# Respreading the late casts of expert weights in a hybrid decoder layer

## What was changed

`pool_late_casts` issues the same casts in the same order, behind other events. Behind tiles 2 to 10 of the first of the two projections nothing changes (18 casts). Then one cast stands behind each query block from 0 on, no longer from 11 on (53 casts, 42 before). Three casts stand behind each of the tiles 0 to 11 of the last projection (36), where four stood behind each of the tiles 2 to 13 (47 casts were left for them). No cast is left for the end.

```diff
-            for g in range(11, 53):
+            for g in range(0, 53):
                 pool.wait_ge(*at("p_q", g))
                 pool_cast(1)
-            for tt in range(2, 14):
+            for tt in range(12):
                 pool.wait_ge(*at("p_pj", 2, tt, 3))
-                pool_cast(4)
-            pool_cast(len(jobs))
+                pool_cast(3)
+            assert job[0] == len(jobs)
```

## The program it belongs to

```python
hn = _rmsnorm(h, norm_xattn_g[l])
mem_n = _rmsnorm(mem, norm_mem_g[l])
h = h + _memory_xattn(hn, mem_n, xattn_w_q[l], xattn_w_kv[l], xattn_w_o[l])
hn = _rmsnorm(h, norm_ffn_g[l])
# top-1 of 4 groups, then top-2 of its 4 experts
for e in range(MOE_EXPERTS):                       # 16
    hid = jax.nn.silu(t @ w_gate[e]) * (t @ w_up[e])   # 2048 -> 512
    out = out + gates[:, e:e + 1] * (hid @ w_down[e])  # 512 -> 2048
return _rmsnorm(h + out, norm_final_g)
```

## The kernel as it stood

| | |
|---|---|
| median of 3 runs | 3242.38 us (3238.55 to 3257.81) |
| the profiled execution's own time | 3249.88 us |
| its span (slowest core, core 5) | 3248.3 us |
| spans of all cores | 3188.6 to 3248.3 us |
| PE (TensorE) busy | 2651.1 us, 82% |
| DVE (VectorE) busy | 1532.7 us, 47% |
| ACT (ScalarE) busy | 1307.5 us, 40% |
| POOL (GpSimd) busy | 883.6 us, 27% |
| DMA moved | 535.88 MB, mean 165 GB/s |

### One profiled run, no edit

The page is one execution under the profiler, slowest core; times in us unless marked ns, Lnnn a source line. Parts: engine busy times, 40 slices in busy tenths (PEclk is TensorE's granted clock), DMA queues, the critical chain, the costliest instruction groups (busy, mean ns, idle before and its releaser), DMA issues.

```text
span 3248.3 us, 69615 instructions; the slowest of 8 cores (3188.6 to 3248.3 us)
## 1 busy us (share of the span) xinstructions
PE 2651.1 (82%) x25764; PEld 1389.1 (43%) x25764; DVE 1532.7 (47%) x2484; ACT 1307.5 (40%) x2639; POOL 883.6 (27%) x1102
## 2 busy tenths in 40 slices
PE   2678989999988967667999999979950888888786
PEld 2334444444544435445444455445530444344343
DVE  4515556666666654445343333233444344444444
ACT  4424455555555534344222222233320344444444
POOL 0012231232243352221000011000003365555555
PEclk9989999999999988887999999989975899999898
DMA  8587658766756559985798299559999566777774
GB/s 216 125 134 123 114 92 134 117 107 120 133 113 123 109 95 146 162 142 123 194 198 259 52 109 110 175 129 203 207 179 173 187 250 248 262 281 284 250 262 160
DMA packets 155705, 535.88 MB, mean 165 GB/s; under 512 B 39600, under 2 KB 56752, under 8 KB 129328
## 3 DMA queue, kind: packets, MB, share of 16 engines
q0 software_dynamic: 87792, 345.86, 51.8%
q1 hardware_dynamic: 61824, 151.55, 18.5%
q10 hardware_dynamic: 5760, 34.02, 3.0%
HBM read 710.06 MB, written 293.08 MB: 309 GB/s over the span
## 4 chain that ended last, share of the span: by engine, by line
PE 51%; DMA 20%; issue 9%; DVE 6%; another core or an unknown queue 5%; POOL 4%; ACT 4%; DVEq 0%; SPq 0%; ACTq 0%; POOLq 0%
PE bk L497 51%; DMA h_s<-big 4%; DMA big<-h_s,big 4%; DMA big<-rkv_s 3%; DMA wdb<-wd_l 2%; DMA rkv_s<-big 2%; DMA big<-x 2%; DMA wgb<-wg_l 1%; POOL big L2296 1%; DVE big L2068 1%; DMA big<-h_s 1%; POOL big L2304 1%; DVE big L1494 1%; ACT big L1068 1%
## 5 line engine op out<-in xcount | busy, mean ns | idle before, releaser
L497 PE MATMUL bk<-big 64*64 64x64 bf16 (+7 forms) x25508 | 2621.0, 276 | 573.5 <-DVE big L1481 86.0
L497 PEld LDWEIGHTS bk<-big 64*64 64x64 bf16 (+3 forms) x25508 | 1358.3, 110 | 1831.8 <-issue 992.0
L1692 DVE TENSOR_TENSOR big<-bk,big 128x512 f32<-128x512 f32 x128 | 85.6, 688 | 295.4 <-PE bk L497 277.9
L1259 ACT ACTIVATE big<-big 128x512 bf16<-128x512 f32 x128 | 80.5, 629 | 341.9 <-DVE big L1692 338.3
L1604 DVE TENSOR_TENSOR big<-bk,big 128x512 bf16<-128x512 f32 x192 | 132.1, 688 | 145.6 <-PE bk L497 145.4
L2068 DVE TENSOR_TENSOR big<-big 128x2048 f32<-128x2048 f32 x48 | 109.8, 2293 | 152.0 <-DMA big<-h_s,big 150.4
L1393 ACT ACTIVATE big<-bk 128x512 bf16<-128x512 f32 x96 | 57.0, 594 | 308.3 <-PE bk L497 308.3
L1193 ACT ACTIVATE big<-bk 128x256 bf16<-128x256 f32 x256 | 97.8, 382 | 169.5 <-PE bk L497 169.0
L2074 DVE SCALAR_TENSOR_TENSOR big<-big 128x2048 f32<-128x2048 f32 x48 | 112.8, 2351 | 99.3 <-POOL big L2325 95.3
L1412 ACT ACTIVATE big<-bk,big 128x512 f32<-128x512 f32 x192 | 131.9, 689 | 52.6 <-PE bk L497 52.6
L1513 DVE SCALAR_TENSOR_TENSOR big<-bk,big 128x512 f32<-128x512 f32 (+1 forms) x108 | 80.7, 747 | 147.8 <-ACT big L1094 87.8
(11 more groups left out here) (167 smaller groups left out, 2467.8 us busy)
## 6 DMA issues: line engine op xcount, KB each, us to landing
big<-x SPq DMA_DIRECT2D x32, 1024.0 KB, 7.9
wgb<-wg_l POOLq DMA_DIRECT2D x64, 512.0 KB, 17.2
wub<-wu_l POOLq DMA_DIRECT2D x64, 512.0 KB, 16.3
wdb<-wd_l POOLq DMA_DIRECT2D x64, 512.0 KB, 14.8
h_s<-big ACTq DMA_DIRECT2D x32, 1024.0 KB, 16.0
rkv_s<-big SPq DMA_DIRECT2D x96, 256.0 KB, 7.5
big<-rkv_s SPq DMA_DIRECT2D x96, 256.0 KB, 8.3
big<-w_in POOLq DMA_DIRECT2D x34, 512.0 KB, 11.6
```

The costliest lines, as they stand in the source:

```text
L497: return pe.e.matmul(o, lhsT=lhsT, rhs=rhs, start=start, stop=stop)
L1259: act.e.activation(out=junk, in_=hb[hb_slot(st, tt)][:, db * 512:(db + 1) * 512], func=AF.Square, accum_out=sts[tt % 4][:, db:db + 1]).the ...
L1692: dve.e.tensor_tensor(out=hb[hb_slot(st, tt)][:, ds_], in0=bank("p_pj", st, tt, db), in1=hb[hb_slot(st, tt)][:, ds_], op=ALU.add).then_inc ...
```

## Measured

The kernel now needs 1.2% less time.

| | before | after |
|---|---|---|
| median (6 runs each) | 3246.91 us | 3212.11 us |
| ratio of times, 95% interval | | 0.9883 (0.9849 to 0.9917) |
| profiled execution's own time | 3249.88 us | 3208.97 us |
| its span (slowest core) | 3248.3 us (core 5) | 3207.1 us (core 3) |
| mean of the 8 spans | 3215.4 us | 3182.8 us |

The medians count every execution, while the ratios in this document leave out those in which the cores of a die ran clearly longer at a lower granted clock (one of the six before, two of the six after), as both kernels do now and then. The ratio is about 38 us of 3247. The work is unchanged, and so are the busy times (PE 2655.8 us after, 2651.1 us before).

What follows compares the result with a forecast made beforehand. The prediction took the DMA queues carrying the bfloat16 casts of expert weights as the bound. Decoding some 34 us sooner and token gathers 3 us shorter make 3242 less 37, about 3205 us, range 3188 to 3224 us.

Steps and rivals of the forecast that it cites:

- The main cause: Before the experts, GpSimd's first weight gathers wait for the last casts, landed at 2492 us, and TensorE's first rank product waits too.
- The ranking as the next limit: After the casts, VectorE's ranking sets the time; decoding begins at 2473.5 instead of 2507.2 us, some 34 us sooner.
- its first weight indices are ready at 2434 us and its last at 2473.4 us: VectorE's ranking behind the last projection keeps its old times, so the inverse product would run by about 2470 us.
- The first token gather: In the chain before the experts, 15.5 us before; no longer shares queues with fresh weight gathers, an estimated 3 us less.
- The end of the casts: Behind the last projection, eleven fewer casts at 5.2 us each end them at least 57 us sooner, near 2435 us.
- The price in attention: Of eleven moved casts about five fit before 1850 us; six stay as a 26 us backlog, ending by 2060 us.
- The case in which the backlog holds up the last projection: Output weight loads and the last projection slip by the casts' 48 us, eating the 37 us: 3253 us; no own chance.

Runs made afterwards that it cites:

- the pair of traces on one chip: The unchanged kernel before and the changed kernel, each traced once more on the same chip; ratio of changed to before 0.9896 (0.9836 to 0.9957).

## Review

### Why the prediction was right, and which terms were off

The changed kernel was forecast at 3205 us, 37 us faster; it measured 3212.11 us against 3246.91 us, a ratio of 0.9883 (0.9849 to 0.9917), or 38 us. The mechanism was right. That the gain came out within a microsecond or so is luck: two of its terms were wrong in size and cancelled.

**The main cause holds: the landing of the last casts was the gate.** Before, GpSimd waited for the last cast of expert weights, issued 56.4 us after the last projection tile's statistics (mean of 8 cores), and only then issued the first weight gathers, on which the ranking's products depended. With the change that cast is issued 46.0 us ahead of the statistics, and the leg from the statistics to the first token gather fell from 110.0 to 85.0 us. With only the 11 casts moved to the query blocks, and the other 36 in the old pattern, the leg was 86.0 us; with the old number of casts beside the projection, only started two tiles sooner, it was 88.4 us. Either half opens the gate for this leg, and the load beside the projection is not what cost. The kernel times of the halves say less than the leg: 0.9959 (0.9908 to 1.0009) with the query-block half alone, 0.9942 (0.9890 to 0.9993) with the projection half alone.

**The ranking as the next limit: right engine, wrong size.** The prediction read VectorE's ranking off the old trace and expected the decoding 34 us sooner. The leg gained 25 us in the mean of 8 cores, and 28.7 us from the slowest core before (113.9 us) to the slowest after (85.2 us). So about 4 of the missing 9 us come from reading one core, whose leg was longer than the mean of 110.0 us, and 5 from a slower ranking, less what a faster decoding gave back. The step that failed is "its first weight indices are ready at 2434 us and its last at 2473.4 us", taken over from the old trace as if VectorE would be as fast again. Before, VectorE had finished ranking when GpSimd's products began; now the two overlap. Four one-hot rows went from 5.21 to 12.28 us, one 128x1536 multiplication from 0.62 to 3.20 us, three one-input operations (the largest 128x256), beside GpSimd's memsets, from 0.92 to 3.50 us: 12.2 us in all. About 3 us came back, as three small operations no longer stood beside the memsets, and the whole ranking, from its first reduction to its last weight indices, went from 57.1 to 65.9 us. The decoding behind it was 3.4 us faster (2.6 instead of 6.0 us to the token gather), as it no longer ran beside the products. With GpSimd's three products held back until the one-hot rows were done, the rows took 5.21 us again, and a 128x16 operation that takes 0.18 us alone took 2.53 us beside those products: whoever comes second waits. The Trainium skill's page "SBUF — State Buffer", section "SBUF: two separate sides", calls the port pair of VectorE and GpSimd an exclusive lock held for the whole instruction, not a split of bandwidth. These runs agree, down to its condition for operations with two inputs in SBUF, which are held only against a GpSimd operation that reads SBUF: before, beside GpSimd's memsets (2466.23 to 2475.1 us), 128x16 operations with one input took 0.83 and 1.38 us, the one with two inputs between them 0.18 us.

```profile
2468.97 0.83 DVE L1843 TENSOR_SCALAR big<-big 128x16 f32<-128x16 f32 x1
2469.91 0.18 DVE L1838 TENSOR_TENSOR big<-big 128x16 f32<-128x16 f32 x1
2470.20 1.38 DVE L1843 TENSOR_SCALAR big<-big 128x16 f32<-128x16 f32 x1
```

**The first token gather: right sign, wrong size.** The prediction gave it 3 us less than its 15.5 us in the chain, an estimate for which it named no row. It fell to 4.2 us, and from its issue to the first copy of transposed tokens the mean went from 18.2 to 5.3 us: 12.9 us. Before, five weight gathers of 2 MB each (128 rows of 8192 bfloat16) were issued between 20 and 15 us ahead of it; now they are issued 48 to 42 us ahead and have landed. With just those five issued right in front of it again, it took 24.9 us instead of 5.3 us, and the kernel kept no clear gain (0.9983, 0.9934 to 1.0031), which is more than these 20 us explain. The Trainium skill's page "DMA: Bandwidth & Descriptors", section "SWDGE vs HWDGE vs iDMA", lists one allocated queue for DMAs that GpSimd issues, so tokens and weights share it; that fits.

**The end of the casts: too late by about 30 us.** The prediction took 5.2 us for each of eleven fewer casts, which is 57 us, and put the end near 2435 us. It named the start two tiles earlier but gave it no time: with that start alone, and all 47 casts behind the projection, the last cast was issued 27.3 us sooner against the statistics (29.1 instead of 56.4 us after them). The last cast was issued at 2357.95 us and, at 47.9 us from issue to landing (median of the last three), had landed by about 2406 us on a core whose tail runs 4 us later. It made no difference, as the ranking ends last from about 2440 us on; the prediction had said that more would come free than could be used.

**The price in attention: right.** A backlog of 26 us, to about 2060 us, was forecast, with no cost. The last of the casts behind query blocks was issued at 2045 us and landed at 2073.8 us, on the old trace at 2030 and 2043.8 us; as attention began 5.6 us later on the new core, that is 24 us of backlog, to about 2068 us on the old clock. The median from issue to landing rose from about 16 to 37 us, as eight stayed in flight. Attention took 253.0 us in both kernels. The loads of the output weights took 10.2 us each (median), not 8.0. The case in which the backlog holds up the last projection did not come; that stage was 2.3 us longer in the mean, and 4.4 us in the pair of traces on one chip. As it was 311.8 us with the query-block half alone, and 315.5 us with the projection half alone, this small cost points to the casts that start behind its first tiles, not to the backlog; at this size that is read off a few traces, not shown.

**The sum as measured** (means of 8 cores): 25.0 us from the ranking leg and 12.9 us from the first gather, less 2.3 us in the projection, 1.7 us in the rest of the experts and 1.3 us of a later start of attention: 32.6 us, by which the mean span fell. The slowest cores of the two traces, core 5 before and core 3 after, are 41.2 us apart. What stays open is whether the rest of the expert work is a few us longer with the change: 1.7 us in one pair of traces, 6.7 us in the other, while it ranges over 14 us among all traces, most of it in TensorE's waits (123 us of the 714.8, 134 us of the 729.0).

### What to carry to other kernels

Background transfers that a later stage must see finished have a deadline; when TensorE idles behind them, read which wait ends last and at what time the next one would end, since that one caps the gain. Take the next one's length from the old trace only after asking which engines will now run beside it: the new limit took 9 us longer than it had off the path. And issue bulk gathers early and the small one that TensorE waits for with a free queue: here that order was worth 13 to 20 us in the wait for the first tokens.

### What the runs showed of the hardware

- Beside a GpSimd product of 128x1536 (2.7 us alone, 3.5 us in turns with VectorE), a VectorE operation with all its operands in SBUF took about the length of GpSimd's, however small it was: 2.53 us for 128x16 instead of 0.18 us, 3.59 us for 128x1024 instead of 1.3 us. In the kernel before, four operations of 128x48 that read PSUM took 0.20 to 0.21 us each beside the same products (2507.32 to 2508.5 us). Moving GpSimd's work behind the large operations only moved the loss to the small ones.
- With eight casts always in flight the queue took one per 4.7 us in attention (45 casts issued from 1840.2 to 2045.1 us). From 1850 to 2034 us the DMA share was 1.00 both there and in the kernel before, where TensorE released one each 4.4 us and they landed in about 16 us: that share did not tell a queue that keeps up from one with a backlog. The time from issue to landing did.
